# Merged VectorE sums and remainders, and exchanged column halves, in the seven-product pairs of a down projection

**Trace summary.** How to read it: one execution, slowest core, us unless ns; L and a number is a source line. 1 busy time by engine, 2 the same in 40 slices (tenths; PEclk the granted TensorE clock), 3 DMA queues, 4 the chain that set the end, 5 groups by cost and what they waited for, 6 DMA issues and landing times.

```text
span 1688.5 us, 23861 instructions
## 1 busy us (share of the span) xinstructions
PE 1677.6 (99%) x8444; PEld 1395.5 (83%) x8444; DVE 1096.1 (65%) x1556; ACT 881.8 (52%) x1318; POOL 61.0 (4%) x114
## 2 busy tenths in 40 slices
PE   9999999999999999999999999999999999999997
PEld 7888888888888888788888878888888888888886
DVE  6444456766665554465766576757978566669798
ACT  6444446766665665444344464545555444455553
POOL 1000011111110101000000000000000000000000
PEclk9999999999999999999999999999999999999999
DMA  8666675766666769767876657665666656668664
GB/s 261 200 186 183 192 198 145 191 175 174 168 182 165 215 181 310 218 189 249 279 231 221 196 167 250 187 189 181 214 196 207 200 185 183 193 185 267 209 211 147
DMA packets 163539, 341.13 MB, mean 202 GB/s; under 512 B 11648, under 2 KB 14672, under 8 KB 162928
## 3 DMA queue, kind: packets, MB, share of 16 engines
q1 hardware_dynamic: 156944, 319.27, 61.3%
q0 software_dynamic: 6368, 20.54, 5.3%
q10 hardware_dynamic: 128, 0.03, 0.0%
HBM read 329.21 MB, written 10.58 MB: 201 GB/s over the span
## 4 chain that ended last, share of the span: by engine, by line
PE 98%; DVE 1%; issue 0%; ACT 0%; DMA 0%; SPq 0%; DVEq 0%; ACTq 0%
PE ps L1158 13%; PE ps L871 11%; PE ps L873 11%; PE ps L872 11%; PE ps L1162 7%; PE ps L686 6%; PE ps L688 6%; PE ps L687 6%; PE ps L1203 4%; PE ps L1204 4%; PE ps L1202 4%; PE ps L1218 2%; PE ps L1219 2%; PE ps L1217 2%; PE ps L936 1%; PE ps L958 1%
## 5 line engine op out<-in xcount | busy, mean ns | idle before, releaser
L1782 DVE TENSOR_TENSOR w_lo<-raw,w_hi 128x1024 fp32r<-128x1024 f32 x524 | 636.2, 1223 | 465.3 <-ACT w_hi L1291 454.1
L1291 ACT ACTIVATE w_hi<-raw 128x1024 fp32r<-128x1024 f32 x547 | 575.0, 1057 | 498.6 <-PE ps L688 147.2
L871 PE MATMUL ps<-w_hi,h_all 128*128 128x512 f32 (+1 forms) x800 | 314.5, 393 | 0.0
L873 PE MATMUL ps<-w_hi,h_all 128*128 128x512 f32 (+1 forms) x800 | 309.0, 386 | 0.0
L872 PE MATMUL ps<-w_lo,h_all 128*128 128x512 f32 (+1 forms) x800 | 308.7, 386 | 0.0
L1158 PE MATMUL ps<-h_all,w_hi 128*128 128x512 f32 x960 | 301.5, 395 | 0.0
L1162 PEld LDWEIGHTS ps<-h_all,w_lo 128*128 128x128 f32 x960 | 180.3, 188 | 42.6
L1162 PE MATMUL ps<-h_all,w_lo 128*128 128x256 f32 x960 | 188.6, 278 | 0.0
L871 PEld LDWEIGHTS ps<-w_hi,h_all 128*128 128x128 f32 x800 | 150.2, 188 | 36.2 <-issue 7.5
L873 PEld LDWEIGHTS ps<-w_hi,h_all 128*128 128x128 f32 x800 | 150.1, 188 | 30.5
L872 PEld LDWEIGHTS ps<-w_lo,h_all 128*128 128x128 f32 x800 | 150.3, 188 | 28.4
(11 more groups left out here) (358 smaller groups left out, 1959.1 us busy)
## 6 DMA issues: line engine op xcount, KB each, us to landing
raw<-in_w_in_dram SPq DMA_DIRECT2D x239, 512.0 KB, 4.0
raw<-in_w_down_dram SPq DMA_DIRECT2D x128, 512.0 KB, 4.6
raw<-in_w_up_dram SPq DMA_DIRECT2D x124, 512.0 KB, 4.3
raw<-in_w_out_dram SPq DMA_DIRECT2D x32, 512.0 KB, 4.4
bias<-bias_table POOLq DMA_DIRECT2D x72, 128.0 KB, 4.2
raw<-in_w_branch_b_dram SPq DMA_DIRECT2D x16, 512.0 KB, 5.8
raw<-in_w_branch_c_dram SPq DMA_DIRECT2D x16, 512.0 KB, 5.4
gate_dram<-stage SPq DMA_DIRECT2D x12, 512.0 KB, 6.3
```

The costliest lines, as they stand in the source:

```text
L871: pe.matmul(acc, h_hi[:, kc, tok], w_hi[:, slot, k, 0:cols], start=kc == 0, stop=False)
L873: mm = pe.matmul(acc, h_lo[:, kc, tok], w_hi[:, slot, k, 0:cols], start=False, stop=kc == KC - 1)
L1291: act.activation(w_hi[:, slot, :, :], raw[:, slot, :, :], ACT.Copy).then_inc(sem("hi_ready"), 1)
L1782: dve.tensor_tensor(w_lo[:, slot, :, :], raw[:, slot, :, :], w_hi[:, slot, :, :].bitcast(F32), ALU.subtract).then_inc(sem("lo_ready"), 1)
```

**Starting point.**

| what | value |
|---|---|
| measured time, median of 3 (lowest to highest) | 1689.22 us (1688.98 to 1689.56) |
| profiled execution, its own time | 1689.82 us |
| its span | 1688.5 us |
| TensorE matmul (PE) busy | 1677.6 us, 99% |
| VectorE (DVE) busy | 1096.1 us, 65% |
| ScalarE (ACT) busy | 881.8 us, 52% |
| granted TensorE clock, mean | 0.999 |

**Task.**

```python
h = rms_norm(x, norm_mlp_pre[l])                 # (256, 2048)
u = jnp.square(jax.nn.relu(h @ w_up[l]))         # (256, 8192)
x = x + rms_norm(u @ w_down[l], norm_mlp_post[l])  # (256, 2048)
```

**Change tried.** The order of the left and right column halves is exchanged in the seven products, so that the unused plain block is row 0 in place of row 1. The rows that are read together then lie at a constant distance. Two of the four sums become one instruction over two rows, and the remainders of one left row and two right rows become one instruction over three rows, which counts both units at once. The latter now stands behind all sums; before, the left row's remainder stood ahead of the last two sums. The instructions that mix the products' sums into the output change their column halves accordingly.

```diff
-            own(1, u_hi[:, odd, low], u_lo[:, odd, low], w4_hi[:, 0, :], w4_lo[:, 0, :]).then_inc(sem("unit_used"), 1)
+            own(1, u_hi[:, odd, low], u_lo[:, odd, low], w4_hi[:, 1, :], w4_lo[:, 1, :]).then_inc(sem("unit_used"), 1)
             pe.wait_ge(sem("lo_ready"), unit + 2)
-            product(sum_bank(h, 0, 0), u_hi[:, 2 * p, low], u_lo[:, 2 * p, low], w4_hi[:, 2, :], w4_lo[:, 2, :],
+            product(sum_bank(h, 1, 0), u_hi[:, 2 * p, low], u_lo[:, 2 * p, low], w4_hi[:, 3, :], w4_lo[:, 3, :],
                     False, False)
...
-        def first_sum(n):
+        def first_sums(n):
             number = SEVEN_OF[n]
             dve.wait_ge(sem("raw_loaded2"), Pos(n).loads())
+            dve.wait_ge(sem("raw_loaded3"), Pos(n + 1).loads())
             if number == 0:
                 dve.wait_ge(sem("mid_stored"), 16)
             wait(dve, sem("t_used"), 2 * number - 1)
             rows = plain_rows(raw)
-            dve.tensor_tensor(t_sum[:, 1, :], rows[:, 1, :], rows[:, 0, :], ALU.subtract).then_inc(sem("t_sums"), 1)
-
-        def second_sum(n):
-
-            dve.wait_ge(sem("raw_loaded3"), Pos(n + 1).loads())
-            rows = plain_rows(raw)
-            dve.tensor_tensor(t_sum[:, 0, :], rows[:, 3, :], rows[:, 1, :], ALU.subtract).then_inc(sem("t_sums"), 1)
+            dve.tensor_tensor(t_sum[:, 0:2, :], rows[:, 2::-2, :], rows[:, 0:2, :], ALU.subtract).then_inc(sem("t_sums"), 2)
...
-        def plain_rest(n, rows):
-
-            dve.wait_ge(sem("hi_ready"), n + 1)
-            wait(dve, sem("unit_used"), n + 1 - RING)
-            dve.tensor_tensor(plain_rows(w_lo)[:, rows, :], plain_rows(raw)[:, rows, :],
-                              plain_rows(w_hi)[:, rows, :].bitcast(F32), ALU.subtract).then_inc(sem("lo_ready"), 1)
+        def plain_rest(n):
+
+            dve.wait_ge(sem("hi_ready"), n + 2)
+            wait(dve, sem("unit_used"), n + 2 - RING)
+            dve.tensor_tensor(plain_rows(w_lo)[:, 1:4, :], plain_rows(raw)[:, 1:4, :],
+                              plain_rows(w_hi)[:, 1:4, :].bitcast(F32), ALU.subtract).then_inc(sem("lo_ready"), 2)
...
             if early:
-                plain_rest(n - 1, slice(0, 1))
-                plain_rest(n, slice(2, 4))
+                plain_rest(n - 1)
                 return
-            first_sum(n - 1)
-            second_sum(n - 1)
-            plain_rest(n - 1, slice(0, 1))
+            first_sums(n - 1)
             last_sums(n - 1)
-            plain_rest(n, slice(2, 4))
+            plain_rest(n - 1)
             for pair in range(2):
                 t_rest(number, pair)
```

More of the change, by code:

```diff
@@ L1226, in seven @@
             pe.wait_ge(sem("lo_ready"), unit + 1)
-            own(1, u_hi[:, odd, low], u_lo[:, odd, low], w4_hi[:, 0, :], w4_lo[:, 0, :]).then_inc(sem("unit_used"), 1)
+            own(1, u_hi[:, odd, low], u_lo[:, odd, low], w4_hi[:, 1, :], w4_lo[:, 1, :]).then_inc(sem("unit_used"), 1)
             pe.wait_ge(sem("lo_ready"), unit + 2)
-            product(sum_bank(h, 0, 0), u_hi[:, 2 * p, low], u_lo[:, 2 * p, low], w4_hi[:, 2, :], w4_lo[:, 2, :],
+            product(sum_bank(h, 1, 0), u_hi[:, 2 * p, low], u_lo[:, 2 * p, low], w4_hi[:, 3, :], w4_lo[:, 3, :],
                     False, False)
-            product(sum_bank(h, 1, 0), s_hi[:, n, 2, :], s_lo[:, n, 2, :], w4_hi[:, 3, :], w4_lo[:, 3, :],
+            product(sum_bank(h, 0, 0), s_hi[:, n, 2, :], s_lo[:, n, 2, :], w4_hi[:, 2, :], w4_lo[:, 2, :],
                     False, False).then_inc(sem("unit_used"), 1)
@@ L1237, in seven @@
             own(6, s_hi[:, n, 1, :], s_lo[:, n, 1, :], t_hi[:, 2, :], t_lo[:, 2, :])
-            product(sum_bank(h, 0, 1), u_hi[:, 2 * p, high], u_lo[:, 2 * p, high], t_hi[:, 3, :], t_lo[:, 3, :],
+            product(sum_bank(h, 1, 1), u_hi[:, 2 * p, high], u_lo[:, 2 * p, high], t_hi[:, 3, :], t_lo[:, 3, :],
                     False, False).then_inc(sem("t_used"), 1)
@@ L1691, in prepare @@
                 act.wait_ge(sem("unit_used"), n + 1 - RING)
-                act.activation(w_hi[:, 2, 0, :], raw[:, 2, 0, :], ACT.Copy).then_inc(sem("hi_ready"), 1)
+                act.activation(w_hi[:, 2, 1, :], raw[:, 2, 1, :], ACT.Copy).then_inc(sem("hi_ready"), 1)
             else:
@@ L1726, in mix_first @@
                 act.wait_ge(sem("rstd_squared"), 1)
-                act.activation(y[:, 0, 2 * W * part:2 * W * part + W], one, ACT.Copy, scale=rstd_sq[:, 0:1]).then_inc(
+                act.activation(y[:, 0, 2 * W * part + W:2 * W * part + 2 * W], one, ACT.Copy, scale=rstd_sq[:, 0:1]).then_inc(
                     sem("mix_s"), 1)
@@ L1732, in mix_out @@
             act.wait_ge(sem("mix_v"), MIX_V[0][part] + m + 1)
-            t, half = [(0, 1), (1, 0), (1, 1)][m - 1]
+            t, half = [(0, 0), (1, 1), (1, 0)][m - 1]
             cols = slice(2 * W * part + W * half, 2 * W * part + W * half + W)
@@ L2436, in last_sums @@
             rows = plain_rows(raw)
-            dve.wait_ge(sem("t_sums"), 4 * number + 1)
+            dve.wait_ge(sem("t_sums"), 4 * number + 2)
             wait(dve, sem("t_used"), 2 * number)
-            dve.tensor_tensor(t_sum[:, 2, :], rows[:, 3, :], t_sum[:, 1, :], ALU.subtract).then_inc(sem("t_sums"), 1)
+            dve.tensor_tensor(t_sum[:, 2, :], rows[:, 2, :], t_sum[:, 1, :], ALU.subtract).then_inc(sem("t_sums"), 1)
             dve.wait_ge(sem("t_sums"), 4 * number + 3)
-            dve.tensor_tensor(t_sum[:, 3, :], rows[:, 2, :], t_sum[:, 2, :], ALU.subtract).then_inc(sem("t_sums"), 1)
-        def plain_rest(n, rows):
-            dve.wait_ge(sem("hi_ready"), n + 1)
-            wait(dve, sem("unit_used"), n + 1 - RING)
-            dve.tensor_tensor(plain_rows(w_lo)[:, rows, :], plain_rows(raw)[:, rows, :],
-                              plain_rows(w_hi)[:, rows, :].bitcast(F32), ALU.subtract).then_inc(sem("lo_ready"), 1)
+            dve.tensor_tensor(t_sum[:, 3, :], rows[:, 3, :], t_sum[:, 2, :], ALU.subtract).then_inc(sem("t_sums"), 1)
+        def plain_rest(n):
[3 more added lines that the diff above has]
+                              plain_rows(w_hi)[:, 1:4, :].bitcast(F32), ALU.subtract).then_inc(sem("lo_ready"), 2)
         def t_rest(number, pair):
@@ L2495, in up @@
                 first_seven = U0[f"down{h}"] + 2
-                first_sum(first_seven)
-                second_sum(first_seven)
+                first_sums(first_seven)
                 last_sums(first_seven)
@@ L2520, in mix_in @@
                 dve.wait_ge(sem("mix_s"), MIX_S[h][part] + 1)
-                pre_add(bank[1], part, 0, 0)
+                pre_add(bank[1], part, 0, 1)
                 return
@@ L2532, in mix_in @@
             if h == 1 and m > 1:
-                t, half = [(0, 1), (1, 0), (1, 1)][m - 2]
+                t, half = [(0, 0), (1, 1), (1, 0)][m - 2]
                 dve.wait_ge(sem("mix_v"), count + 1)
@@ L2548, in evacuate @@
             if h == 0:
-                dve.wait_ge(sem("mix_s"), MIX_S[0][part] + 2 + [0, 2, 1, 3][2 * half + t])
+                dve.wait_ge(sem("mix_s"), MIX_S[0][part] + 2 + [1, 3, 0, 2][2 * half + t])
             else:
```

**After the run.** About level: a run takes 0.26% more time than it did.

The changed kernel takes 1693.77 us (median of 13 runs, 1690.96 to 1695.49), the kernel before 1688.71 us (13 runs on the same chips, 1688.20 to 1689.96): 5.1 us more by the medians. The ratio is estimated at 1.0026, 95% interval 1.0019 to 1.0033; the two medians alone give 1.0030. The profiled execution took 1693.77 us, its span is 1692.5 us, 4.0 us longer than before; the mean granted TensorE clock is 0.998, against 0.999 before.

What follows compares the result with a forecast made beforehand. The prediction took TensorE to bound the kernel and summed 1689.2 + 1.0 (the wait at the two halves' starts) + 0.2 (the later reload) = 1690.4 us, range 1689.0 to 1693.0.

Steps and rivals of the forecast that it cites:

- None of the work lies on the path; VectorE will wait longer for TensorE.: Down parts: the 6 to 7 us taken from VectorE in all are off the path, since TensorE bounds the kernel.
- The later reload: After the start of `down1`: left slot reloads later, together with the right; a pair may lose 0.3 us, summed as 0.2.
- the way to a slower end: Paired loads taking 6.2 us everywhere: round 10.55 against 10.2 us, 1697 us; slower by over 0.2% had chance 0.14.
- The wait at the two halves' starts: First product waits for the merged remainder: about 0.65 us lost, 0.2 of it before; some +1 us at both starts.
- 0.15 us for the sums ahead: Start of `down1`: sums ahead of the merged remainder save 0.15 us, so the remainders end near 1519.6.
- 0.2 us of the wait as lost before: Start of `down1`: TensorE already waits 0.21 us at the second product, so 0.2 of the 0.65 us was lost before.
- The saving on VectorE: Each of 24 pairs: two sums save 0.16 us, remainders about 0.1; some 0.3 us a pair, 6 to 7 in all.

**Why the prediction was wrong.**

The forecast was 1690.4 us, in a range up to 1693.0; the kernel took 1693.77, 5.1 us more than before.

**The main cause.** A pair here is the two weight blocks, in the ring slots (load buffers) 2 and 3, that are multiplied in seven products; plain units are the ordinary weight blocks between two pairs. VectorE, the loads and the two slots form a closed round: two loads, the sums of weight blocks, the remainder that gives the slots back, the next two loads. Before, slot 2 was given back at the third of VectorE's instructions for a pair and its load began some 2.5 us ahead of slot 3's (both issues within 2.81 us in the trace, each taking 0.34). The change puts slot 2's remainder behind all sums and lets the first sum wait for both loads. The round then takes about 10.0 to 11.2 us, TensorE's pair with its two plain units 10.2, so a load that lands a little late is a wait of TensorE. The number that shows it: with loads of half the bytes and every instruction else as changed, the kernel took 1690.47 us, 1.5 us above the kernel before in place of 5.1, and VectorE's sums waited 5.8 us for loads in place of 29.3. With the two remainders put back apart, slot 2's ahead of the last two sums, it took 1689.11 us, as before. Of the 5.1 us some 3.6 are lost in this way, in pairs behind the two halves' starts, and 1.4 by one wait at each of these starts.

**"None of the work lies on the path; VectorE will wait longer for TensorE."** This is the step that failed. VectorE's sums did wait for TensorE before, 13.9 us in 15 of the 24 pairs, but that wait was the margin of the round. It went to 1.2 us, and the sums' wait for loads from 2.7 to 29.3 us. The trace of before had the parts for adding up the round: the time from the remainder's end to a landed load, the sums and the remainder. The Trainium skill ("Perfetto Trace Analysis", section "Optimization Strategy") says that the same gap repeating on the engine that should be saturated can mean too few buffers. The trace fits this, though no run here adds a slot: nine of the 22 pairs behind the starts have the same wait of TensorE for the remainder, 0.19 to 1.02 us, each behind a load that could not be issued sooner because its slot was in use.

**The later reload, sized at 0.2 us in a single pair.** The mechanism was named, with a round of 10.55 us as the way to a slower end (0.35 us in some 20 pairs, 1697 us), but it was held to one pair. Measured: with the remainders apart only at the two starts, the kernel still took 1692.58 us, so the later pairs lose 3.6 us; the trace of the changed kernel has 3.0 us there. The loads of the pairs began later, and taken together they were not slower (median 4.6 us from issue to landing, before and after). But of two that were issued within 0.4 us of each other the first landed in 4.1 us (median) and the second in 5.2 (4.9 to 6.2), where slot 3's load had taken 4.6 before; the merged sum waits for that second one. It took 6.2 us in two of 20 such pairs, not everywhere.

**What the late load needs to do harm.** It does little alone: in the kernel before, with slot 2's load merely held until slot 3's remainder was done, the time was 1689.79 us, not distinct from before, and a round in its trace 9.49 us, because the first sum ran while the second block was landing. With the changed kernel's two first sums taken apart again it took 1691.13 us, 2.1 us above the kernel before in place of 5.1. So most of the later pairs' loss needs both halves of the change: the remainder behind the sums, and the sum that waits for both loads. And the remainder behind the sums does two things: it starts the load late, and TensorE's first product waits for it. With the merged sums and the late load, but slot 2's remainder ahead of the last two sums, the kernel took 1690.56 us, 1.5 us above the kernel before, and TensorE waited at second products alone. By the medians some 2 us of the later pairs' 3.6 us then hang on the first product's wait; the intervals overlap, so this share is not settled.

**The wait at the two halves' starts, sized at 1.0 us in all.** Right in place, too small: 1.4 us by the two kernels that differ in it (1693.77 us, and 1692.58 us with the remainders apart at the starts: 5.06 and 3.64 us above the kernel before). At the start of the second half TensorE began the first product 0.94 us after the matmul before it, where 0.23 is usual: 0.71 us lost. The forecast took off 0.15 us for the sums ahead; they saved nothing: from the first sum to the remainder VectorE took 7.28 us before (1510.64 to 1517.92) and 7.34 us after (1512.09 to 1519.43). And it counted 0.2 us of the wait as lost before already; that was a wait of the weight load, and the matmuls there ran on within 0.06 us of their usual distance.

**The saving on VectorE, sized at 0.3 us a pair.** It is not there in the time that a pair holds the engine. From the first sum's start to the remainder's end a pair took 4.36 us before (1198.97 to 1203.33) and 4.34 us after (1201.24 to 1205.58).

**What to carry to other kernels.**

An instruction that gives a buffer back is worth keeping early, even when joining it to a later one would save work: add up the whole round (load, use, release, load) before and after, and compare it with the time that the bound engine needs per round, not with that engine's waits in the old trace. An idle time of an engine off the path, seen round after round, can be the round's margin; where a change takes from it, look at what the round's slowest loads do, not at their median. And a merged instruction waits for the last of its inputs: splitting it can be worth more than the instruction saved.

**What the runs showed of the hardware that had not been expected.**

Merging VectorE instructions of 512 columns saved almost nothing. A pair in the timeline before, VectorE's rows alone:

```profile
1198.97 0.69 DVE L2425 TENSOR_TENSOR t_sum<-raw 128x512 f32<-128x512 f32 x1 [1.09 <-PE ps L1219]
1199.58 0.69 DVE L2431 TENSOR_TENSOR t_sum<-raw 128x512 f32<-128x512 f32 x1
1200.18 0.69 DVE L2447 TENSOR_TENSOR w_lo<-raw,w_hi 128x512 fp32r<-128x512 f32 x1
...
1200.79 0.68 DVE L2439 TENSOR_TENSOR t_sum<-raw,t_sum 128x512 f32<-128x512 f32 x1
...
1201.50 0.69 DVE L2441 TENSOR_TENSOR t_sum<-raw,t_sum 128x512 f32<-128x512 f32 x1
1202.11 1.22 DVE L2447 TENSOR_TENSOR w_lo<-raw,w_hi 128x1024 fp32r<-128x1024 f32 x1
```

And one after:

```profile
1201.24 1.23 DVE L2426 TENSOR_TENSOR t_sum<-raw 128x1024 f32<-128x1024 f32 x1 [1.14 <-DMA raw<-in_w_down_dram]
...
1202.50 0.69 DVE L2434 TENSOR_TENSOR t_sum<-raw,t_sum 128x512 f32<-128x512 f32 x1
1203.22 0.69 DVE L2436 TENSOR_TENSOR t_sum<-raw,t_sum 128x512 f32<-128x512 f32 x1
1203.83 1.75 DVE L2442 TENSOR_TENSOR w_lo<-raw,w_hi 128x1536 fp32r<-128x1536 f32 x1
```

Each lasts 0.69 us, but one that does not need the result ahead of it starts 0.60 to 0.61 us after it, and one that does, 0.71 to 0.72 us. Two such sums in a row thus hold the engine 1.21 us, the merged one 1.26 with the dependent sum behind it. Before, a remainder stood between the first sums and the dependent one, so that no wait for a result fell there. The Trainium skill ("VectorE: DVE Perf Modes", section "The TRN2 errata — SBUF-src ops pay a fixed extra latency per instruction") says that a single large tile pays a fixed latency once where many small ones pay it each time. The durations here agree (0.69, 1.22 and 1.75 us for one, two and three rows, so 0.16 us a piece that does not grow), but of that piece 0.08 to 0.09 us was hidden where the next instruction did not need the result.

The time also became less steady: 13 runs of the changed kernel spread over 4.5 us, those of the kernel before over 1.8 us. With the round as long as TensorE's pair, the spread of the landings can enter the time; that this is its source was not tested.
